# Sending the first projection's weights without a wait, and moving the gate product behind four tiles

**Trace summary.** One profiled execution on the slowest core, in us unless ns is written; L12 is line 12 of the kernel. 1 busy time (PEld: TensorE's weight loads), 2 busy tenths in 40 slices (PEclk: granted clock), 3 DMA queues, 4 the chain that ended last, 5 costly groups with the idle time before them and its releaser, 6 DMA issues.

```text
span 1509.5 us, 24400 instructions
## 1 busy us (share of the span) xinstructions
PE 1411.4 (94%) x10741; PEld 946.2 (63%) x10741; DVE 429.2 (28%) x929; ACT 255.4 (17%) x576; POOL 157.2 (10%) x121
## 2 busy tenths in 40 slices
PE   7998999899999979985999999999995979999998
PEld 6888996677777758434545554555553744766673
DVE  1626644242253065133111110211124061000001
ACT  2442022121010012420111111112121021100000
POOL 1020000406666000000000000000006000000000
PEclk9999999899999989995999999999997999999999
DMA  8414010835433744745899899889568050334430
GB/s 310 164 56 140 1 57 0 245 105 167 139 116 132 93 150 102 304 156 179 309 345 332 329 367 317 326 334 375 177 240 227 0 223 0 112 123 156 167 112 28
DMA packets 103068, 272.33 MB, mean 180 GB/s; under 512 B 5628, under 2 KB 37472, under 8 KB 103008
## 3 DMA queue, kind: packets, MB, share of 16 engines
q1 hardware_dynamic: 98128, 259.93, 49.7%
q0 software_dynamic: 3792, 11.00, 2.9%
q10 hardware_dynamic: 1088, 0.52, 0.2%
HBM read 269.34 MB, written 2.10 MB: 180 GB/s over the span
## 4 chain that ended last, share of the span: by engine, by line
PE 89%; DVE 7%; ACT 2%; issue 1%; DMA 0%; POOL 0%; DVEq 0%; POOLq 0%
PE bank L1503 25%; PE bank L1938 15%; PE bank L1971 8%; PE bank L2077 7%; PE bank L1510 6%; PE bank L1781 5%; PE bank L1886 4%; PE bank L1481 3%; PE bank L1913 2%; PE bank L1812 2%; PE bank L1636 2%; PE bank L1638 1%; PE bank L1948 1%; PE bank L1760 1%; PE bank L1834 1%
## 5 line engine op out<-in xcount | busy, mean ns | idle before, releaser
L1503 PE MATMUL bank<-xT,arena 128*128 128x256 f32 x1856 | 415.2, 384 | 4.2 <-issue 1.4
L1503 PEld LDWEIGHTS bank<-xT,arena 128*128 128x128 f32 x1856 | 354.5, 192 | 61.9 <-issue 9.0
L1938 PE MATMUL bank<-arena 128*32 128x352 f32 x3072 | 228.7, 459 | 1.0 <-DVE arena L1087 1.0
L1938 PEld LDWEIGHTS bank<-arena 128*32 128x32 f32 x3072 | 100.2, 110 | 126.6 <-issue 125.4
L1971 PE MATMUL bank<-arena 128*32 128x256 f32 x2112 | 115.6, 379 | 0.0
L2077 PE MATMUL bank<-arena 128*128 128x512 f32 x256 | 111.0, 592 | 0.0
L1971 PEld LDWEIGHTS bank<-arena 128*32 128x32 f32 x2112 | 67.8, 110 | 45.1
L2077 PEld LDWEIGHTS bank<-arena 128*128 128x128 f32 x256 | 48.6, 190 | 58.2 <-issue 57.9
L1781 PE MATMUL bank<-arena 128*128 128x512 f32 x176 | 77.5, 594 | 0.0
L1110 DVE TENSOR_TENSOR arena<-arena,bank 128x352 f32<-128x352 f32 x24 | 12.5, 522 | 196.5 <-PE bank L1938 196.5
L1481 PE MATMUL bank<-const,arena 128*128 128x128 f32 x288 | 41.8, 288 | 26.0 <-DVE arena L1131 19.2
(11 more groups left out here) (338 smaller groups left out, 1461.9 us busy)
## 6 DMA issues: line engine op xcount, KB each, us to landing
arena<-moe_w SPq DMA_DIRECT2D x64, 1408.0 KB, 9.1
arena<-ffn_w SPq DMA_DIRECT2D x33, 1024.0 KB, 7.8
arena<-moe_w SPq DMA_DIRECT2D x32, 1024.0 KB, 7.4
arena<-gdn_w_in SPq DMA_DIRECT2D x8, 2048.0 KB, 9.7
arena<-w_up SPq DMA_DIRECT2D x8, 2048.0 KB, 8.2
arena<-w_down SPq DMA_DIRECT2D x8, 2048.0 KB, 8.0
arena<-moe_w SPq DMA_DIRECT2D x24, 384.0 KB, 7.5
arena<-s_w_glu SPq DMA_DIRECT2D x4, 2048.0 KB, 11.0
```

The costliest lines, as they stand in the source:

```text
L1503: last = mm(bank[:, at:at + SEQ], w[:, k, P * m:P * m + P], x[:, k, :], start=(k == 0), stop=(k == KT - 1))
L1938: last = mm(banks[i][32 * q:32 * q + 32, 0:EW1], xg[:, EK * s + kk, 32 * t:32 * t + 32], w[:, kk, EW1 * q:EW1 * q + EW1], start=(s == 0 an ...
```

**Old kernel.**

- median of three runs: 1516.45 us (1516.19 to 1519.16)
- the profiled execution's own time: 1511.28 us
- its span: 1509.5 us
- TensorE matmul busy: 1411.4 us, 94% of the span
- VectorE, ScalarE, GpSimd busy: 429.2, 255.4, 157.2 us
- mean granted TensorE clock: 0.969 of full speed

**Task.**

```python
def gdn_mixer(x, w_in, conv_w, a_log, dt_bias, norm_g, w_out):
    proj = x @ w_in                      # 1024 x 4112: q, k, v, z and 16 gate columns
    qkv, z, b, a = jnp.split(proj, ...)
    qkv = jax.nn.silu(causal_dwconv(qkv, conv_w)).astype(f32)
...
    beta = jax.nn.sigmoid(b.astype(f32))
    g = -jnp.exp(a_log.astype(f32)) * jax.nn.softplus(a.astype(f32) + dt_bias.astype(f32))
    o = gated_delta_rule_chunked(q, k, v, g, beta)
```

**Patch.** The two waits ahead of the slab transfers are gone. The gate product becomes a function that TensorE calls ahead of tile 4, and ScalarE's part of the gates is called after it has taken tiles 0 to 3, ahead of tile 4. VectorE's program is as before: it waits for the gate product, makes g, and then starts the convolution.

```diff
             sp.dma_start(xres[:], A["x"][0].rearrange("(n p) d -> p n d", p=P)).then_inc(x_loaded, 16)
             w_in = A["gdn_w_in"][0].rearrange("(k p) f -> p k f", p=P)
-            sp.wait_ge(vecs_loaded, 48)
-            sp.wait_ge(ba_w_loaded, 16)
             for b in range(8):
...
-            act.wait_ge(ba_v, 1)
-            link(A_(tmp_b, tmp_a, ACT.Abs, bias=zero_c))
...
+            def gates():
+
+                act.wait_ge(ba_v, 1)
+                link(A_(tmp_b, tmp_a, ACT.Abs, bias=zero_c))
...
-                if b:
+                if b == 0:
+                    gates()
+                else:
                     take_silu(b - 1)
...
-            w_ba = region(38984, KT, 16)
-            pe.wait_ge(ba_w_loaded, 16)
-            for n in range(NT):
-                last = token_major(banks[6 + n][:, 0:16], xT, w_ba, n)
-            last.then_inc(ba_done, 1)
+            def gate_product():
+
+                w_ba = region(38984, KT, 16)
+                pe.wait_ge(ba_w_loaded, 16)
+                for n in range(NT):
+                    last = token_major(banks[6 + n][:, 0:16], xT, w_ba, n)
+                last.then_inc(ba_done, 1)
...
             for m in range(24):
+                if m == 4:
+                    gate_product()
                 if m == 8:
                     cumulated_g()
```

More of the change, by code:

```diff
@@ L1224, in _ @@
             take_xT()
-            act.wait_ge(ba_v, 1)
-            link(A_(tmp_b, tmp_a, ACT.Abs, bias=zero_c))
[L1228 to L1231, removed]
+            def gates():
+                act.wait_ge(ba_v, 1)
+                link(A_(tmp_b, tmp_a, ACT.Abs, bias=zero_c))
+                link(A_(tmp_b, tmp_b, ACT.Exp, bias=zero_c, scale=-1.0))
+                A_(a_log, a_log, ACT.Exp, bias=zero_c).then_inc(ba_a, 1)
+                A_(tmp_b, tmp_b, ACT.Ln, bias=one_c).then_inc(ba_a, 1)
+                link(A_(beta, ba[:, :, 0:8], ACT.Sigmoid, bias=zero_c))
             def decays():
```

**Outcome.** Change in run time: +0.21%.

The changed kernel takes 1518.66 us against 1515.4 us (medians of 22 runs each): a ratio of 1.0021, with a 95% interval of 1.0011 to 1.0031. It is slower by about 3.3 us, where 0.7 us less was forecast. The fastest runs (1509.77 and 1512.81 us) and the slowest (1519.16 and 1522.49 us) lie as far apart. The profiled executions are quick ones of each kernel and differ by 2.7 us (spans of 1509.5 and 1512.2 us).

What follows compares the result with a forecast made beforehand. Bound at the start by a chain: small vectors, x's transposes, then gapless TensorE. Saving 3.5 us on the gate product against 2.1 to 3.4 us idle nets 0.1 to 1.4 us less: 1515.7 us, range 1513.0 to 1518.2.

Steps and rivals of the forecast that it cites:

- The gate product covers the load: At the kernel's start: the first slab lands while the gate product runs, so the projection never waits for weights there.
- The gate product will run at 3.5 us behind four tiles: Behind four projection tiles: its 32 matmuls run at the square sums' pace, 3.47 us, not 6.98 us, saving 3.5 us.
- The slab is there at 15.6 to 16.9 us: First slab: remaining bytes at about 390 GB/s end near 15.6 us, landing 16.9 us with x's lag; TensorE idles 2.1 to 3.4 us.
- TensorE's slow start will only move: Projection's beginning: 29.35 us for 128 matmuls, 1.7 us too much; this slowness should only move.
- The way to a loss that the prediction named: Projection's start: without gate-product warming, slow pace lasts some 10 us, costs 5 not 1.7 us; about 1519 us; slower by over 0.2%: 0.10.
- The gates reach VectorE and ScalarE later, and there is slack: Gates arrive some 15 us later; cumulated sums are wanted only before tile 8, and both engines have slack until then.

**Why the prediction was wrong.**

The forecast was a small gain, 1515.7 us with a range up to 1518.2 us: without the gate product in front TensorE would wait 2.1 to 3.4 us for the first weight slab, and the product would cost 3.5 us behind the fourth tile, together 0.1 to 1.4 us less than the 6.98 us that it cost in front. Measured were 1518.66 us against 1515.4 us.

**The main cause.** Before the change TensorE did the gate product in 6.98 us while the first weight slab was on its way; the slab landed at 19.1 us, and the product ended at 20.44 us. All but 1.3 us of the product was free. After the change TensorE waits for the slab through 6.3 of those 7 us, starts the projection only 0.68 us earlier, and then does the product in 3.48 us that nothing covers. At 53.59 us of the kernel before, the changed one is 2.98 us behind, of the 3.3 us between the medians. Moving the gate product alone, with the transfers as before, took 1519.0 us (ratio 1.0024, 1.0012 to 1.0036); taking the waits away alone, with the product in its place, took 1516.15 us (1.0005, 0.9994 to 1.0015). So the move makes the loss, and the earlier transfer gives nothing back.

**"The gate product covers the load": right.** The prediction said so, and also that x would land as before; it did, at 9.0 us against 8.8 us.

**"The gate product will run at 3.5 us behind four tiles": right.** It took 3.48 us. But this saving of 3.5 us could only count if TensorE had the projection's weights soon after 13.46 us.

**"The slab is there at 15.6 to 16.9 us": wrong, and this step failed.** It landed at 19.63 us, and TensorE's wait from 13.46 us was 6.3 us in place of 2.1 to 3.4 us. The estimate took the engines for nearly idle after 7.5 us, divided the bytes that were left by 390 GB/s, and added at most 1.3 us, the time by which x had landed after its transfer rate dropped. Two terms were too small.

- The engines were not nearly idle. The small transfers of GpSimd's queue cost engine time out of proportion to their bytes. In the kernel before, from 7.5 to 9.75 us, GpSimd's queue took 75.7% of the time of the 16 engines to move 0.16 MB; the prediction read the low transfer rate there as free time. In the changed kernel the transfers ran at 135 to 309 GB/s between 8.25 and 11.25 us, in place of 390. With the norm vectors sent later, 96 small packets with 0.01 MB still took 51.6% of the engines in these 3 us. So all bytes up to the end of the first slab would have been moved by about 17.25 us and not by 15.6 us (read from the kernel that holds the second slab back until the first has landed).
- The engines do not finish together. In that same kernel 0.13 MB of 5.24 MB were left at 17.25 us and took 2.1 us more, at 120, 52 and 5 GB/s, and the increments of the slab's semaphore were spread from 17.14 to 19.37 us. Holding the second slab back moved the landing by only 0.26 us, so the first slab hardly waits for what is queued behind it. Why some engines are late stays open.

The norm vectors themselves were in the estimate, and they do count: with them out of the way the slab landed at 16.22 us and the kernel took 1515.88 us, level with the one before. Even then the new order of work wins nothing.

**"TensorE's slow start will only move": right here.** The first four tiles took 15.63 us; eight tiles together took 29.54 us against 29.35 us. The way to a loss that the prediction named was that the gate product warms TensorE up, so that without it the projection stays slow for longer, for some 1519 us. It did not go that way: the granted clock rises at 23.62 us in the kernel before, whose projection starts at 20.44 us, and at 22.96 us in the changed one, where it starts at 19.76 us. So the gate product in front had not shortened the slow beginning. That 1519 us lies close to the measured time is chance.

**The gates reach VectorE and ScalarE later, and there is slack: right.** They came 18.4 us later (38.90 against 20.48 us; some 15 us were forecast). The cumulated sums still start right behind tile 7 in the changed kernel, as they did before: the eighth tile ends at 52.78 us, and the sums' main part starts at 52.90 us.

**What to carry to other kernels.**

Work that runs while a needed transfer is on its way is free, however slow its pace; before it is moved, look up when that transfer lands, not only whether anything waits for it. Here the cover ended 1.3 us after the landing, and no wait showed it. A transfer sent earlier lands earlier only if the engines have room. A low transfer rate is not an idle engine: read the busy share beside it. Count the engine time of the small transfers, not their bytes, and add a tail for the last engine.

**What the runs showed of the hardware.**

**TensorE's clock fell in the wait.** Stretches of the changed kernel (length, then busy us and records of TensorE's matmuls, of its weight loads, of VectorE, ScalarE and GpSimd; granted clock; busy share of the transfer engines; GB/s):

```profile
16.00:17.00 1.00, 0.00 (x0) 0.00 (x0) 0.00 (x0) 0.00 (x0) 0.00 (x0) 0.56 1.05 395
17.00:19.70 2.70, 0.00 (x0) 0.00 (x0) 0.00 (x0) 0.00 (x0) 0.00 (x0) 0.50 1.05 387
19.70:23.00 3.30, 3.24 (x8) 2.64 (x9) 0.00 (x0) 0.00 (x0) 0.00 (x0) 0.51 1.05 387
23.00:24.00 1.00, 1.00 (x6) 0.87 (x5) 0.00 (x0) 0.00 (x0) 0.00 (x0) 1.00 1.04 381
```

TensorE was idle from 12.73 us, after the transposes. The clock's first record in this trace, from 12.72 us, is at the upper level; from 16.13 to 22.96 us it is at the lower one, 1.2 GHz, and the first 3.3 us of the projection run there, 8 records where some 15 fit at 0.216 us. In the kernel before the rows read 1.00 for the same stretch, yet the pace there is as slow (6.98 us for a gate product that takes 3.48 us later). Its first record begins at 23.62 us, and the view prints 1.00 where there is none. So a 1.00 ahead of the first record, and with it the statement that the clock of the kernel before was at the upper level throughout its first 130 us, is not to be trusted. The Trainium skill, "TensorE: Matmul & The Clock Gate", section "What's actually happening", has it that "the default state is throttled, and activity releases the throttle"; the slow gate product at the start of the kernel before and the fall in the idle stretch of the changed one agree.

**The clock can fall while short matmuls run in the middle of the projection, and does not always.** The square sums, 32 short matmuls, are such a place. Rows of the kernel before, and then of the one with the waits alone taken away (stretch with its columns as above, and for the second the pieces of the chain):

```profile
92.00:100.00 8.00, 8.00 (x43) 7.20 (x44) 0.00 (x0) 0.74 (x2) 0.00 (x0) 1.00 0.00 0
```

```profile
92.00:100.00 8.00, 8.00 (x28) 6.84 (x29) 0.00 (x0) 0.00 (x0) 0.00 (x0) 0.57 0.00 0
...
89.74 4.25 PE bank L1544 x32
93.99 9.57 PE bank L1501 x32
```

Both kernels came to this point at the same time (the square sums start at 89.74 us in both), and did the same work. In one execution the clock stayed at 2.4 GHz; in the other it was at the lower level from 92.2 to 99.1 us, and the square sums and the next 32 records took 4.25 + 9.57 us in place of 3.47 + 7.01 us, 3.3 us more. One such fall is as large as the whole effect of the change, so only many runs, or a point ahead of it in the trace, can show an effect of this size. With the gate product among the tiles there is one more place for it: in the kernel with the second slab held back the clock was at the lower level from 38.8 to 45.6 us, and the four tiles behind the gate product took 16.43 us in place of 13.91 us. That the short matmuls bring the fall about is read from where it comes; no run tried it.
